# Expert weights read in 16 KB runs, and the up projection accumulated in four PSUM banks at once

### What is the reference?

```python
    def expert_block(args):
        e, xb = args
        hu = xb @ w_up[e] + b_up[e]
        g = jnp.minimum(hu[:, :D_FF], SWIGLU_LIMIT)
        lin = jnp.clip(hu[:, D_FF:], -SWIGLU_LIMIT, SWIGLU_LIMIT)
        glu = g * jax.nn.sigmoid(SWIGLU_ALPHA * g)
        return ((lin + 1.0) * glu) @ w_down[e] + b_down[e]

    y_rows = lax.map(expert_block, (blk_expert, x_rows)).reshape(n_rows, d)
```

### Which lines change?

An item of expert weights is now a quarter (up) or a half (down) of each partition's eight consecutive rows of the matrix, so that it is read in runs of 16 KB for each partition, where the runs were 2 KB (up) and 4 KB (down). Partition p of piece k holds row 8p+k, so the columns of the gathered tokens and of the hidden values are stored in that order (`by8`, `of8`). A piece of the up projection now has all 2048 columns of one slice of the contraction, and its 12 matmuls go to four banks that are held over the eight pieces. PSUM is split into rings of four (up), two (down) and two banks (the rest). The hidden values are computed once for an expert, after its last up piece (`dve_hidden`), with two buffers for each of the intermediates. GpSimd's pieces are the last of each projection. ScalarE copies both halves of the output, VectorE none. The split of pieces runs three ahead of the piece that the order of work has come to, where it ran two ahead. The overflow block is changed in the same way. In the diff, cut to the stage of the 32 experts, `e` is an engine and `up`/`on` are semaphore counts.

```diff
@@ -194,6 +194,10 @@
         items.append((key, lambda slot: [(slot[:, 0:k * n].rearrange("p (k n) -> p k n", k=k),
                                           w[:, c0:c1].rearrange("(k p) n -> p k n", p=128))]))
 
+    def rows8(key, w, q):
+
+        items.append((key, lambda slot: [(slot[:, :], w.rearrange("(p r) n -> p (r n)", p=128)[:, 4096 * q:4096 * q + 4096])]))
+
     def ada(j):
         kcols(("ada", j), io["ada_w"], 512 * j, 512 * j + 512)
 
@@ -208,11 +212,11 @@
         kcols(("wout", j), io["w_out"], 512 * j, 512 * j + 512)
     for e in range(NE + 1):
         if e < NE:
-            for q, c0 in enumerate((0, 1024, 512, 1536)):
-                kcols(("e", e, q), io["exp_w_up"][e], c0, c0 + 512)
+            for q in range(4):
+                rows8(("e", e, q), io["exp_w_up"][e], q)
         if e:
             for q in range(2):
-                kcols(("e", e - 1, 4 + q), io["exp_w_down"][e - 1][512 * q:512 * q + 512, :], 0, 1024)
+                rows8(("e", e - 1, 4 + q), io["exp_w_down"][e - 1], q)
     for l in range(2):
         for n, a, b in (("sbq", 0, 512), ("sbk", 512, 1024), ("sbv", 1024, 1536), ("nq", 2048, 2560),
...
@@ -1156,11 +1160,10 @@
     ysum = [xg[0], xg[1], ac, og]
     msq = ms[0:4]
     hot = ms[0:2]
-    sg_, sl_, ss_ = ms[2:5]
+    sg_, sl_, ss_ = ms[2:4], ms[4:6], [C("dwa", 0, 512), rstd]
     vq, vq2 = ms[4], ms[5]
-    pm = Ring(banks[0:7])
-    tb = banks[7]
-    rings.append(pm)
+    pu, pd, pm = Ring(banks[0:4]), Ring(banks[4:6]), Ring(banks[6:8])
+    rings += [pu, pd, pm]
     NP = 12 * NE
     ov, oa, og_ = Steps(sems, "o.dve"), Steps(sems, "o.act"), Steps(sems, "o.pool")
...
@@ -1175,17 +1178,29 @@
         return items[index[("e", 0, 0)] + n // 2][0]
 
     def on_pool(n):
-        return n % 6 == 5
+        return n % 12 in (3, 7)
 
     def lo(n):
         return ("m.loP" if on_pool(n) else "m.loV"), n
 
     for n in range(0, NP, 2):
         spent[piece_key(n)] = [lo(n), lo(n + 1)]
+
+    def by8(x, hf):
+
+        return x[:, :].rearrange("p (j c) -> p j c", j=8)[:, :, 64 * hf:64 * hf + 64]
+
+    def of8(x):
+        return x[:, :].rearrange("p (c j) -> p j c", j=8)
 
     def new_tables(e):
         n = 8 * (e // 8) + 8 + 2 * (e % 8)
         return [n, n + 1] if e % 8 < 4 and n < NE else []
+
+    def up_cols(q):
+
+        c0 = 1024 * (q % 2) + 512 * (q // 2)
+        return slice(c0, c0 + 512)
 
     def raw(n):
...
@@ -1219,35 +1236,35 @@
         e.wait_ge(*on("m.xl", 2 * n + 1))
         if n == 0:
             e.wait_ge(*on("m.bias"))
-        for hf in range(2):
-            for gl in range(2):
-                q = 2 * hf + gl
-                b, was = pm.take(("up", 4 * n + q), [("m.g" if gl == 0 else "m.l", 2 * n + hf)])
-                room(e, was)
-                c0 = 1024 * gl + 512 * hf
-                mm(e, b[:, :], selb[:, n:n + 1].to_broadcast([96, 128]), bsp[:, c0:c0 + 512], True, False)
-                for pc in range(2):
-                    p = up_at(n) + 2 * q + pc
-                    wh = whi[p % 4][:, :].rearrange("p (k n) -> p k n", k=4)
-                    wl = wlo[p % 4][:, :].rearrange("p (k n) -> p k n", k=4)
-                    e.wait_ge(*on(*lo(p)))
-                    for k in range(4):
-                        ins = three(e, b[:, :], xs[:, 1024 * pc:1024 * pc + 1024], k, wh[:, k, :], wl[:, k, :], False,
-                                    pc == 1 and k == 3)
-                    ins.then_inc(up("m.pc", p), 1)
+        bs = []
+        for q in range(4):
+            b, was = pu.take(("up", 4 * n + q), [("m.g" if q % 2 == 0 else "m.l", 2 * n + q // 2)])
+            room(e, was)
+            mm(e, b[:, :], selb[:, n:n + 1].to_broadcast([96, 128]), bsp[:, up_cols(q)], True, False)
+            bs.append(b)
+        for k in range(8):
+            p = up_at(n) + k
+            if k == 4 and new_tables(n):
+                pe_tables(e, new_tables(n))
+            e.wait_ge(*on(*lo(p)))
+            for q in range(4):
+                c = up_cols(q)
+                ins = three(e, bs[q][:, :], xs[:, 1024 * (k // 4):1024 * (k // 4) + 1024], k % 4, whi[p % 4][:, c],
+                            wlo[p % 4][:, c], False, k == 7)
+            ins.then_inc(up("m.pc", p), 1)
 
     def pe_turn_h(e, n):
         for hf in range(2):
             b, was = pm.take(("h", 2 * n + hf), [("m.hl", 2 * n + hf)])
             room(e, was)
-            e.wait_ge(*on("m.act", 2 * n + hf))
+            e.wait_ge(*on("m.act", 2 * n + 1))
             for k in range(4):
                 ins = e.transpose(b[:, blk_(k)], ac[:, 512 * hf + 128 * k:512 * hf + 128 * k + 128], ident)
             ins.then_inc(up("m.hT", 2 * n + hf), 1)
 
     def pe_down(e, n):
-        b0, was0 = pm.take(("o0", n), [("m.oA", n)])
-        b1, was1 = pm.take(("o1", n), [("m.oV", n)])
+        b0, was0 = pd.take(("o0", n), [("m.oA", n)])
+        b1, was1 = pd.take(("o1", n), [("m.oA", n)])
         room(e, was0)
         room(e, was1)
...
@@ -1419,22 +1428,22 @@
         act(e, rstd[:, :], rstd[:, :], ACT.Exp, scale=-0.5).then_inc(up("m.rstd"), 1)
         for blk in range(NB):
             e.wait_ge(*on("m.row", 2 * blk + 1))
-            act(e, hrow[blk][:, 512:1024], pm.at(("m.row", 2 * blk + 1))[:, :], ACT.Copy).then_inc(up("m.rowA", blk), 1)
+            act(e, by8(hrow[blk], 1), of8(pm.at(("m.row", 2 * blk + 1))), ACT.Copy).then_inc(up("m.rowA", blk), 1)
         e.wait_ge(*on("m.gd"))
         act(e, gt[:, :, :], gt[:, :, :], ACT.Exp).then_inc(up("m.gexp"), 1)
         e.wait_ge(*on("m.gmt"))
         act(e, gmT[:, :], pm.at(("m.gm",))[0:32, :], ACT.Copy).then_inc(up("m.gmT"), 1)
         act_turn_x(e, 0)
-        act_piece(e, 0)
-        act_piece(e, 1)
+        for p in range(3):
+            act_piece(e, p)
         for n in range(NE):
+            for pc in range(1 if n > 1 else 0, 9 if n else 8):
+                act_piece(e, up_at(n) + pc + 3)
             for hf in range(2):
-                for pc in range(4):
-                    act_piece(e, up_at(n) + 4 * hf + pc + 2)
-                if n or hf:
-                    e.wait_ge(*on("m.act", 2 * n + hf - 1))
+                if n:
+                    e.wait_ge(*on("m.act", 2 * n + hf - 2))
                 e.wait_ge(*on("m.g", 2 * n + hf))
-                act(e, ss_[:, :], sg_[:, :], ACT.Sigmoid, scale=1.702).then_inc(up("m.sig", 2 * n + hf), 1)
+                act(e, ss_[hf][:, :], sg_[hf][:, :], ACT.Sigmoid, scale=1.702).then_inc(up("m.sig", 2 * n + hf), 1)
             if n + 1 < NE:
                 act_turn_x(e, n + 1)
             if n:
@@ -1449,18 +1458,20 @@
         act_overflow(e)
 
     def act_down(e, n):
-        for pc in range(4):
-            act_piece(e, down_at(n) + pc + 2)
+        for pc in range(1, 5 if n < NE - 1 else 1):
+            act_piece(e, down_at(n) + pc + 3)
         if n:
             e.wait_ge(*on("og", n - 1))
         e.wait_ge(*on("m.pc", down_at(n) + 3))
-        act(e, og[:, 0:512], pm.at(("o0", n))[:, :], ACT.Copy).then_inc(up("m.oA", n), 1)
+        for c in range(2):
+            ins = act(e, og[:, 512 * c:512 * c + 512], pd.at((f"o{c}", n))[:, :], ACT.Copy)
+        ins.then_inc(up("m.oA", n), 1)
 
     def act_overflow(e):
         e.wait_ge(*on("m.ovi"))
         nov = e.value_load(ovi[0:1, 31:32], min_val=0, max_val=NOV)
         e.wait_ge(*on("m.pc", NP - 1))
-        e.wait_ge(*on("m.loV", NP - 2))
+        e.wait_ge(*on("m.loV", NP - 1))
         e.wait_ge(*on("og", NE - 1))
         for ob in range(NOV):
...
@@ -1629,18 +1633,19 @@
         e.wait_ge(*v.last())
         e.tensor_copy(ovi[0:1, 0:15], ovl[0:1, 0:15]).then_inc(up("m.ovi"), 1)
 
-    def dve_half(e, n, hf, bg, bl, pg, pl, name):
-
-        k = 2 * n + hf
-        e.wait_ge(*on(name + "pc", pg))
-        ts(e, sg_[:, :], bg[:, :], 7.0, ALU.min).then_inc(up(name + "g", k), 1)
-        e.wait_ge(*on(name + "pc", pl))
-        ts(e, sl_[:, :], bl[:, :], 7.0, ALU.min, -7.0, ALU.max).then_inc(up(name + "l", k), 1)
-        e.wait_ge(*on(name + "l", k))
-        stt(e, sl_[:, :], sl_[:, :], 1.0, sg_[:, :], ALU.add, ALU.mult).then_inc(v.up() if name == "m." else ov.up(), 1)
-        e.wait_ge(*(v.last() if name == "m." else ov.last()))
-        e.wait_ge(*on(name + "sig", k))
-        tt(e, ac[:, 512 * hf:512 * hf + 512], sl_[:, :], ss_[:, :], ALU.mult).then_inc(up(name + "act", k), 1)
+    def dve_hidden(e, n, bs, last, name, w):
+
+        e.wait_ge(*on(name + "pc", last))
+        for hf in range(2):
+            ts(e, sg_[hf][:, :], bs[2 * hf][:, :], 7.0, ALU.min).then_inc(up(name + "g", 2 * n + hf), 1)
+            ts(e, sl_[hf][:, :], bs[2 * hf + 1][:, :], 7.0, ALU.min, -7.0, ALU.max).then_inc(up(name + "l", 2 * n + hf), 1)
+        for hf in range(2):
+            e.wait_ge(*on(name + "l", 2 * n + hf))
+            stt(e, sl_[hf][:, :], sl_[hf][:, :], 1.0, sg_[hf][:, :], ALU.add, ALU.mult).then_inc(w.up(), 1)
+        for hf in range(2):
+            e.wait_ge(*w.last())
```

(123 more changed lines are left out.)

### What did one profiled run look like?

The page is one execution under the profiler, slowest core; times in us unless marked ns, Lnnn a source line. Parts: engine busy times, 40 slices in busy tenths (PEclk is TensorE's granted clock), DMA queues, the critical chain, the costliest instruction groups (busy, mean ns, idle before and its releaser), DMA issues.

```text
span 3423.3 us, 34901 instructions
## 1 busy us (share of the span) xinstructions
PE 2965.5 (87%) x13175; PEld 2215.8 (65%) x13175; DVE 2113.6 (62%) x2994; ACT 1422.6 (42%) x1800; POOL 625.8 (18%) x275
## 2 busy tenths in 40 slices
PE   3996897699999979999999736988899989789998
PEld 2455664577777757777777524775677768566776
DVE  4246632798899889988988642365544434654443
ACT  1134221366666656666666411333233223433331
POOL 0203400132333323333332220100000200000002
PEclk7995568699999999999999865998899999789999
DMA  6222202389999979999999760212011222111111
GB/s 226 74 87 74 99 1 85 141 326 337 343 333 336 342 266 338 332 331 344 337 337 337 260 224 1 95 67 74 25 50 50 89 91 79 50 50 50 50 50 50
DMA packets 250420, 584.67 MB, mean 171 GB/s; under 512 B 7952, under 2 KB 19216, under 8 KB 249584
## 3 DMA queue, kind: packets, MB, share of 16 engines
q1 hardware_dynamic: 235568, 531.91, 43.3%
q0 software_dynamic: 13040, 41.30, 3.2%
q10 hardware_dynamic: 1616, 8.82, 0.6%
HBM read 565.23 MB, written 25.69 MB: 173 GB/s over the span
## 4 chain that ended last, share of the span: by engine, by line
PE 54%; DVE 23%; ACT 8%; DMA 7%; issue 7%; ACTq 0%; DVEq 0%; SPq 0%; POOLq 0%; POOL 0%
PE ps L149 52%; DVE t_wl L153 9%; DMA t_w<-in_exp_w_up 5%; ACT t_wh L169 5%; DVE t_ms L161 2%; PE ps L2073 1%; DVE t_ms L157 1%; DVE t_a L161 1%; DVE t_xt L153 1%; DVE t_s L2672 1%; ACT t_s L169 1%; DMA t_yl<-yrd 1%; ACT L169 1%; ACT t_a L169 1%; DVE t_cst L153 1%
## 5 line engine op out<-in xcount | busy, mean ns | idle before, releaser
L149 PE MATMUL ps<-t_wh,t_xt 128*128 128x512 f32 x3168 | 1060.6, 407 | 87.1 <-DVE t_wl L153 66.4
L153 DVE TENSOR_TENSOR t_wl<-t_w,t_wh 128x2048 fp32r<-128x2048 f32 x330 | 815.3, 2518 | 98.3 <-ACT t_wh L169 98.3
L149 PEld LDWEIGHTS ps<-t_wh,t_xt 128*128 128x128 f32 x3168 | 600.4, 190 | 256.1 <-issue 49.8
L169 ACT ACTIVATE t_wh<-t_w 128x2048 fp32r<-128x2048 f32 x396 | 731.7, 1916 | 33.9 <-DMA t_w<-in_exp_w_up 18.2
L149 PE MATMUL ps<-t_wl,t_xt 128*128 128x512 f32 x1584 | 627.1, 396 | 0.0
L153 POOL TENSOR_TENSOR t_wl<-t_w,t_wh 128x2048 fp32r<-128x2048 f32 x66 | 348.0, 5273 | 551.7 <-ACT t_wh L169 551.7
L149 PE MATMUL ps<-t_hh,t_ph 128*128 128x512 f32 x800 | 329.9, 412 | 28.7 <-DVE t_hl L153 22.5
L149 PEld LDWEIGHTS ps<-t_wl,t_xt 128*128 128x128 f32 x1584 | 300.3, 190 | 65.9
L149 PE MATMUL ps<-t_hl,t_ph 128*128 128x512 f32 x800 | 322.2, 403 | 0.0
L149 PE MATMUL ps<-t_hh,t_pl 128*128 128x512 f32 x800 | 321.5, 402 | 0.0
L153 POOL TENSOR_TENSOR t_pl<-t_w,t_ph 128x1024 fp32r<-128x1024 f32 (+1 forms) x32 | 76.0, 2374 | 1127.1 <-ACT t_ph L169 1127.1
(11 more groups left out here) (375 smaller groups left out, 4050.2 us busy)
## 6 DMA issues: line engine op xcount, KB each, us to landing
t_w<-in_exp_w_up SPq DMA_DIRECT2D x132, 2048.0 KB, 9.2
t_w<-in_exp_w_down SPq DMA_DIRECT2D x66, 2048.0 KB, 9.1
t_w<-in_w_in SPq DMA_DIRECT2D x27, 2048.0 KB, 7.6
t_w<-in_ada_w SPq DMA_DIRECT2D x12, 2048.0 KB, 7.9
t_w<-in_w_out SPq DMA_DIRECT2D x6, 2048.0 KB, 7.6
t_yl<-yrd POOLq DMA_DIRECT2D x16, 512.0 KB, 6.6
t_w<-in_cmp_w SPq DMA_DIRECT2D x4, 2048.0 KB, 8.4
xd<-t_xT ACTq DMA_DIRECT2D x2, 2048.0 KB, 6.3
```

Of the source, the lines that this page charges most:

```text
L149: return e.matmul(out, lhsT, rhs, start=start, stop=stop, skip_group_check=True)
L153: return e.tensor_tensor(out, a, b, op)
L169: return e.activation(out, a, f, bias=bias, scale=scale, accum_out=acc)
```

### How fast was the old version?

| what | value |
|---|---|
| time, median of 3 | 3426.05 us (3420.05 to 3426.61) |
| the profiled execution | 3425.15 us, span 3423.3 us |
| TensorE matmul busy | 2965.5 us (87%) |
| VectorE busy | 2113.6 us (62%) |
| ScalarE busy | 1422.6 us (42%) |
| GpSimd busy | 625.8 us (18%) |
| an item of the up projection, issue to landing | 9.2 us median, 2048 KB |
| an item of the down projection, issue to landing | 9.1 us median, 2048 KB |

### Did it help?

Run time went down by 1.1%.

The changed kernel takes 3385.91 us (median of 4, 3383.17 to 3387.33), the kernel before beside it 3425.47 us: a ratio of 0.9887, 95% interval 0.9870 to 0.9904, or 39.6 us less. The profiled execution spans 3381.3 us where the one before spanned 3423.3 us, 42.0 us less.

The account below looks back on a forecast made before the run. TensorE's matmuls, 37.9 us an expert, were the floor, so at most 60 us to gain. Expected: 38.6 us an expert, 1.2 x 32 = 38 us saved, nothing elsewhere: 3388 us, 3360 to 3428 us in 8 of 10 cases.

Parts of the forecast that it names:

- The total: Whole kernel: 3388 us expected, from 1.2 us saved for each of 32 experts; faster by over 0.2% at 0.78.
- nothing elsewhere: Outside the loop over 32 experts: no time gained or lost beyond the 38 us saved in the loop.
- The main cause: Expert weight loads: 12.6 MB would take 29 to 31 us in place of 35, so loads stop setting the pace.
- The cover for the one long stretch on VectorE: Hidden values, about 7.5 us on VectorE, covered by three pieces split ahead, 8.8 us of TensorE's work.
- GpSimd's places: GpSimd's last piece: about 8.8 us available for a high part of 1.9 us and its own 5.3 us.
- VectorE's load: Each expert: VectorE loses one copy of 0.68 us, which ScalarE takes with time to spare.
- The floor of TensorE: Expert loop: matmuls unchanged in number, 37.9 us an expert at least, so at most 60 us to gain.
- The strongest way to the slower side: Long VectorE stretch and late GpSimd pieces delay TensorE 1 us more per expert: about 3458 us; slower by over 0.2% 0.13.

### Why was the prediction right in its total and wrong in several of its steps?

**The total.** 3388 us were forecast and 3385.91 us measured, against 3425.47 us for the kernel before. The forecast was the difference of 1.2 us saved for each of 32 experts and nothing elsewhere. By the scatters of the experts' outputs in the traces, the first 30 steps from expert to expert saved 2.2 us each in the mean, 66.3 us in all, and 24.3 us came back elsewhere, 42.0 us of the span. Two errors cancelled, and that the total came so near is luck.

**The main cause, and the step that failed.** The step was: faster loads in 16 KB runs stop setting the pace, and this is what is saved. Its first half held: from 1000 to 1200 us the queue of the weights went at 400 GB/s while busy, 358 before, so an expert's 12.6 MB took about 31 us of it in place of 35. The second half failed. With the long runs alone put into the kernel before (the weights then lie in another order than the multiplies take them for; all sizes and counts are the same), an up item landed in 8.3 us in place of 9.2 and the kernel took 3425.18 us, ratio 1.0001 (0.9991 to 1.0010). The gain needs the new order of work. The prediction had read one turn of the chain of waits in the kernel before, 39.7 us long with a load of 9.2 us in it, as the only loop. That kernel had a second turn of 39.9 us that holds no load: TensorE's down projection, ScalarE's copy and high parts, VectorE's low parts, the first half of the hidden values in the middle of the up projection, the next high and low part, and TensorE again. The changed order takes the hidden values once, behind pieces that are already split, with the down projection to run meanwhile, and its chain shows this turn no more. The two turns in the chain of waits of the kernel before (start, us, what; only where each begins and ends):

```profile
1109.37 9.24 DMA t_w<-in_exp_w_up
...
1149.08 9.29 DMA t_w<-in_exp_w_up
...
1348.91 7.54 PE ps L149 x40
...
1388.82 7.54 PE ps L149 x40
```

With the new order and the old short runs the kernel took 3403.77 us (0.9942, 0.9924 to 0.9961), about 21 of the 40 us. What then set the pace was the loop of load, high part, hidden values and low parts; there the long runs count, and with them TensorE's gaps before the high parts' matmuls nearly vanish (1.1 us in 200 us, 9.4 before). They are worth the other 18 us.

**The cover for the one long stretch on VectorE.** The prediction priced the hidden values at 7.5 us and let three split pieces, 8.8 us of TensorE's work, cover them. The stretch took 8.2 us (1051.43 to 1059.62 us) and three pieces are 8.4 us (12 matmuls in 2.8 us each), so the cover held with less room than priced. The third piece is needed: split two ahead, the kernel took 3681.58 us. GpSimd's places, which the prediction only found harmless, are needed as well: with GpSimd's low parts in their old places the changed kernel took 3545.51 us, since VectorE came 3.4 us late with the fourth down piece and TensorE's granted clock was then 0.50, so that the piece's 12 matmuls took 5.49 us in place of 2.8.

**VectorE's load.** The copy of 0.68 us moved off VectorE stood in the prediction without a price in its sum. With this copy put back on VectorE alone the changed kernel took 3399.65 us, about 14 us more. That the strided multiply of the hidden values would cost VectorE more was not seen at all: 0.69 us each before, 1.22 to 1.25 us after, so 1.1 us an expert. This is more than the copy gave back.

**The floor of TensorE.** The prediction took 37.9 us an expert for TensorE's own work and so 60 us for the most to gain. That was too high: the changed kernel turns in 37.5, and its first 30 steps alone saved 66.3 us. The 37.9 us were TensorE's busy share of a window. By the same reckoning 198.89 us for 516/96 = 5.4 experts are 37.0 us each in the changed kernel. Two things can make the difference, and they were not told apart. Busy time of pipelined matmuls may contain part of the short gaps before low parts: the mean of one matmul of a high part fell from 406 to 399 ns as the gaps went. And the window before held more matmuls of the index tables, which only some experts have: 48 in 5.5 us, against 32 in 3.7 us.

**Nothing elsewhere.** The strongest way to the slower side was a long stretch on VectorE that TensorE must wait out. It did not come between experts and did come where nothing overlaps it. TensorE stood idle 7.1 us in the first expert, 8.4 us in the last and 8.6 us in the overflow block, where the kernel before had gaps of 0.8, 1.3 and 1.8 us; these places cost 7.5, 7.6 and 7.5 us, and 1.7 us came behind them.

**What stays open.** Which piece of the new order removes the turn of 39.9 us is read from the chains. The four banks and the single stretch of hidden values were not tried without the rest, and the look-ahead of three by itself made the kernel before slower (3474.9 us). A rival was not tried at all: GpSimd's new places alone, in the kernel before. In its turn of 39.9 us the low part of VectorE's that began at 1375.70 us took 5.40 us in place of 2.28 us, while GpSimd wrote one from 1373.95 to 1378.95 us, and the 3.1 us between them are more than the 2.2 us that a step gained.

### What carries over to other kernels?

When several engines and the DMA are near 90% busy, look for every loop of nearly the same length before crediting one: the chain of waits names the one that came last, and shortening it alone may give nothing. A late step that interrupts a stream of work (here the activations) belongs where the consumer already has enough prepared work to outlast it, and its cost at the first and last turn has to be added. Near TensorE's limit, count the slower matmuls behind a gap too: with GpSimd's low parts in their old places a gap of 3.4 us was followed by 12 matmuls at a granted clock of 0.50, 5.49 us in place of 2.8, and cost 6.1 us. The gaps of the kernel before, 1.3 us at most from 1000 to 1200 us, left the granted clock at 1.00.

### What did the runs show of the hardware?

With both inputs read at a stride of eight float32 values VectorE took nearly twice as long: products of 128x512 took 0.69 us with adjacent elements and 1.22 to 1.25 us at 32 bytes' stride. The output was also written in another order, in runs of 64 elements, and the two were not told apart. The Trainium skill says in SBUF — State Buffer, Specifications (TRN2), that SBUF has lines of 16 bytes and that each access which crosses into a new line pays a penalty. By that rule every read here pays, and the longer time agrees with it.

VectorE and GpSimd held each other up. A low part of VectorE's (an fp32 subtraction, both inputs in SBUF) took 5.27 us in place of 2.28 us when GpSimd had begun one of its own 1.9 us earlier, and it ended 2.15 us behind GpSimd's. With pieces split two ahead, one of GpSimd's took 11.0 us, beside three of VectorE's. Indirect DMAs on GpSimd show it as well. The scatter took 1.0 us before and 5.3 us (median) after, where it is issued among VectorE's low parts: one ran from 1103.33 to 1108.71 us while VectorE wrote low parts until 1107.74 us. It took 1.0 us again when VectorE copied half of the output from PSUM just ahead of it:

```profile
L1778 POOL DMA_INDIRECT yrd<-t_og,t_idx x6 | 6.1, 1015 | 90.2 <-DVE t_og L1714 90.2
```

The Trainium skill, SBUF — State Buffer, Who interferes with whom, describes a port pair that VectorE and GpSimd take for a whole instruction, the other one waiting, also where VectorE has two inputs in SBUF and GpSimd's instruction reads SBUF. The times of the subtractions agree with that; that the scatter waits by the same rule is an inference. Since the scatter is off the path, its length cost nothing that the chains show.

Packets of about 5.8 KB in the mean (531.91 MB in 91952) moved at 388 GB/s while busy over the whole program, against 359 GB/s at 2.3 KB. From 1000 to 1200 us, with expert weights alone in the queue, it was 400 GB/s in runs of 16 KB and 358 GB/s in runs of 2 and 4 KB.
